# Where VectorE computes the activations of h among the weight residuals of a mixture-of-experts loop

## The diff under test

VectorE's order in the expert loop; the two other engines' orders, the instructions and their number stay. Both calls of `swiglu` stand two residuals earlier; `h_lo_out(0)` too, while `h_lo_out(1)` and `x_lo_out` stay at the end.

```diff
-                lo(0, 1, 2, 3, 4, 5, 6, 7, 8, 9, 10, 11, 12, 13)
+                lo(0, 1, 2, 3, 4, 5, 6, 7, 8, 9, 10, 11)
                 swiglu(0)
-                lo(14, 15, 16, 17)
+                lo(12, 13, 14, 15)
                 h_lo_out(0)
-                lo(18, 19, 20, 21)
+                lo(16, 17, 18, 19)
                 swiglu(1)
-                lo(22, 23)
+                lo(20, 21, 22, 23)
                 h_lo_out(1)
                 x_lo_out(b + 1)
```

## The program it belongs to

```python
def expert_block(args):
    e, rows = args
    xb = xt[rows]
    gu = xb @ w_gu[e] + b_gu[e]                 # 128x1024 @ 1024x2048
    gate = jnp.minimum(gu[:, ::2], SWIGLU_LIMIT)
    lin = jnp.clip(gu[:, 1::2], -SWIGLU_LIMIT, SWIGLU_LIMIT)
    glu = gate * jax.nn.sigmoid(gate * SWIGLU_ALPHA)
    return ((lin + 1.0) * glu) @ w_down[e] + b_down[e]   # 128x1024 @ 1024x1024
```

## Where the time went without the edit

| | before |
|---|---|
| time, median of 3 | 1859.05 us (1858.64 to 1861.97) |
| the profiled execution: time, span | 1861.24 us, 1859.5 us |
| PE busy | 1719.8 us (92%) |
| DVE busy | 1535.9 us (83%) |
| ACT busy | 1191.4 us (64%) |
| weight residuals, line 1247, both buffers | 840 of 1220 ns |
| blocks (copies of `sel_c`, line 611) | 35 |
| two activations of one half 0, start of line 1259 | 1001.74 and 1038.74 us |

### Its profile

The page is one execution under the profiler, slowest core; times in us unless marked ns, Lnnn a source line. Parts: engine busy times, 40 slices in busy tenths (PEclk is TensorE's granted clock), DMA queues, the critical chain, the costliest instruction groups (busy, mean ns, idle before and its releaser), DMA issues.

```text
span 1859.5 us, 24375 instructions
## 1 busy us (share of the span) xinstructions
PE 1719.8 (92%) x7558; PEld 1354.8 (73%) x7558; DVE 1535.9 (83%) x1747; ACT 1191.4 (64%) x1441; POOL 226.4 (12%) x242
## 2 busy tenths in 40 slices
PE   6999779995999999999999999999999999999977
PEld 5877557543777777777777777777777777777746
DVE  3599574316999999999999999999999999999843
ACT  3322474121777787777777877777777777777652
POOL 0000000001211211121111111211111111111100
PEclk9999888996999999999999999999999999999989
DMA  8112111642999999949999395799999999999621
GB/s 287 61 45 91 45 46 68 237 167 90 319 359 375 376 362 361 379 138 328 355 381 367 110 349 207 266 366 362 378 368 366 365 377 369 361 369 373 237 57 45
DMA packets 133569, 491.13 MB, mean 264 GB/s; under 512 B 6692, under 2 KB 7332, under 8 KB 133478
## 3 DMA queue, kind: packets, MB, share of 16 engines
q1 hardware_dynamic: 121110, 445.02, 63.3%
q0 software_dynamic: 11856, 43.52, 8.9%
q10 hardware_dynamic: 576, 2.23, 0.4%
HBM read 464.54 MB, written 26.21 MB: 264 GB/s over the span
## 4 chain that ended last, share of the span: by engine, by line
PE 58%; DVE 23%; issue 12%; ACT 4%; DMA 1%; POOL 0%; DVEq 0%; SPq 0%; POOLq 0%; ACTq 0%
PE ps L1320 55%; DVE UTr L1247 8%; DVE X L1264 3%; DVE X L1259 2%; DVE R1r L1247 2%; DVE X L1260 2%; ACT R2r L870 2%; PE ps L1559 2%; DVE X L1269 1%; DVE Xr L1253 1%; PE ps L1584 1%; DMA sum_rows<-X 0%; DMA X<-in_x 0%; DVE mx L1053 0%; PE ps L1329 0%
## 5 line engine op out<-in xcount | busy, mean ns | idle before, releaser
L1247 DVE TENSOR_TENSOR UTr<-ring,R2r 128x1024 fp32r<-128x1024 f32 x560 | 653.9, 1220 | 46.2 <-ACT R2r L870 37.1
L1320 PE MATMUL ps<-R2r,R4r 128*128 128x512 f32 x1960 | 640.2, 396 | 4.7 <-DVE UTr L1247 4.7
L870 ACT ACTIVATE R2r<-ring 128x1024 fp32r<-128x1024 f32 x560 | 573.5, 1056 | 89.7 <-PE ps L1320 88.8
L1320 PE MATMUL ps<-UTr,R4r 128*128 128x512 f32 x1120 | 438.6, 392 | 0.0
L1320 PEld LDWEIGHTS ps<-R2r,R4r 128*128 128x128 f32 x1960 | 366.6, 189 | 90.8 <-DVE Xr L1253 11.3
L1320 PE MATMUL ps<-R1r,R4r 128*128 128x512 f32 x1400 | 386.3, 390 | 0.0
L1247 DVE TENSOR_TENSOR R1r<-ring,R1r 128x1024 fp32r<-128x1024 f32 x280 | 333.1, 1220 | 7.3
L870 ACT ACTIVATE R1r<-ring 128x1024 fp32r<-128x1024 f32 x280 | 287.7, 1052 | 31.0 <-PE ps L1320 31.0
L1320 PEld LDWEIGHTS ps<-R1r,R4r 128*128 128x128 f32 x1400 | 262.8, 188 | 55.4
L1320 PEld LDWEIGHTS ps<-UTr,R4r 128*128 128x128 f32 x1120 | 210.9, 188 | 45.7
L611 POOL CAST sel_c<-sel_tab 128x128 fp32r x35 | 86.0, 2458 | 654.2 <-PE ps L1320 654.2
(11 more groups left out here) (235 smaller groups left out, 1582.0 us busy)
## 6 DMA issues: line engine op xcount, KB each, us to landing
ring<-in_w_gate_up SPq DMA_DIRECT2D x128, 2048.0 KB, 12.0
ring<-in_w_down SPq DMA_DIRECT2D x64, 2048.0 KB, 10.2
ring<-in_w_in SPq DMA_DIRECT2D x9, 2048.0 KB, 8.9
ring<-in_w_o SPq DMA_DIRECT2D x2, 2048.0 KB, 7.9
ring<-in_w_ple_gate SPq DMA_DIRECT2D x2, 2048.0 KB, 12.8
X<-in_x SPq DMA_DIRECT2D x4, 512.0 KB, 6.8
ring<-in_w_attn_out SPq DMA_DIRECT2D x1, 2048.0 KB, 7.7
ring<-in_w_conv_out SPq DMA_DIRECT2D x1, 2048.0 KB, 7.7
```

The source lines that it names most:

```text
L870: nc.scalar.activation(w_hi[p % NB], raw_piece(p), ACT.Copy).then_inc(hi_ready, 1)
L1247: nc.vector.tensor_tensor(w_lo[p % NB], raw_piece(p), w_hi[p % NB].bitcast(F32), ALU.subtract).then_inc(lo_ready, 1)
L1320: return nc.tensor.matmul(o, a, b, start=start, stop=stop, **kw)
```

## Timing with the edit

Slower: a run takes 0.97% more time than it did.

| | before | after |
|---|---|---|
| time, median | 1858.91 us (1858.64 to 1861.97) | 1878.11 us (1877.1 to 1878.58) |
| ratio to before, 95% interval | | 1.0097 (1.0085 to 1.0109) |
| span of the profiled execution | 1859.5 us | 1875.3 us |
| low part of x (L1236), the one ahead of the loop to the last | 463.4 to 1759.7: 1296.3 us | 462.3 to 1774.6: 1312.3 us |
| one block, first activation to the next | 37.00 us | 37.47 us |

The kernel became slower by 0.97%, 18 us by the ratio. In the two profiled executions, whose spans differ by 15.8 us, it lies in the expert loop: from the low part of x that VectorE computes ahead of the loop to the one at the loop's end they differ by 1312.3 - 1296.3 = 16.0 us. That is 0.47 us for each of the 34 steps from one block to the next.

The account below looks back on a forecast made before the run. Bound: TensorE from piece 20, then VectorE's first activation through the low part of h's second half. 17.10 + 0.04 + 12.43 + 2.65 + 4.54 + 0.68 + 0.06 = 37.50 us; 17.5 us more over 35 blocks, 1876.5 us (1867 to 1883).

Parts of the forecast that it names:

- The time and its sum: Expert loop: one block's cycle through TensorE and VectorE sums to 37.50 us, 0.50 more than before; 1876.5 us in all.
- The wait of 1.14 us disappears: TensorE's wait for the second activation goes as both activations end about 1.8 us earlier; 40 us if nothing else bound.
- its rival: TensorE's last down pieces don't stall on the low part of h's second half: 1819 us; faster by over 0.2%, 0.09.
- Which move costs: VectorE's order: activations gain 1.8 us, but two more residuals before the low part of h's second half take 2.27 us.
- ScalarE and the loads keep ahead: Expert loop: ScalarE's sigmoids and high parts, and the loads, should keep ahead in the new order; no size given.

## Looking back

### Why the prediction was right, and in which step it was not

**The main cause.** The change made each step from one block of the expert loop to the next 0.47 us longer (37.47 against 37.00 us). The loop's cycle goes through TensorE from weight piece 20 to the end of the first gate/up half, then through everything VectorE has in its order between the first activation and the low part of h's second half, for which TensorE waits ahead of piece 20. Before the change the way into it was residual 13, which waited for ScalarE's high part of piece 13, and this one for piece 7 to be used. Moving the first activation ahead of residuals 12 and 13 put one residual more into this cycle (1.13 us) and the bias matmuls (0.44), and took out only ScalarE's high part of piece 13 (1.10). With the first activation moved alone the kernel took 1877.83 us, as long as with both moves (1878.11); with the second moved alone it took 1860.35 us beside 1860.7 before. With the wait ahead of piece 20 taken out of the changed order, by the low part of h's second half two residuals earlier, it took 1806.44 us.

**The time and its sum: right.** Forecast were 1876.5 us (1867 to 1883) and 37.50 us a block; measured are 1878.11 and 37.47. Term by term, from the trace after: TensorE from piece 20 to the end of the bias matmuls 17.08 us (forecast 17.10); to the activation 0.03 (0.04); first activation, eight residuals and one low part 12.43 (12.43); second activation 2.65 (2.65); four residuals 4.54 (4.54); the low part and the hand-over 0.74 (0.74). The sum held because it closed the cycle through the last wait of the stretch, and didn't stop at the wait that disappears. The forecast counted 35 blocks at 0.50 us, 17.5 us; the traces show 34 steps at 0.47 us, 16.0 us, for the first block has no block ahead of it. The medians differ by 19.2 us, and the profiled executions by 15.9 us (1861.24 and 1877.1). What of this lies between the traces and the medians isn't located; the runs of before alone spread over 3.3 us (1858.64 to 1861.97). So the last 1.6 us between 1876.5 and 1878.11 say nothing for or against the sum.

The Trainium skill, PSUM — Partial Sum Buffer, section "Engine vs sequencer instructions", calls the queues of ScalarE and VectorE strict FIFO, first in, first out. The trace after the change agrees: ScalarE had the high part of piece 12 out at 1004.24 (start 1003.18, 1.06 us), and yet VectorE sat idle until 1005.00 behind the wait of the activation that stood first, 0.86 us in each block. In this idle time residual 12 could have run, had it stood ahead of the activation.

**The wait of 1.14 us disappears: right, but it was under-priced.** TensorE's wait for the second activation is gone, and a wait of 1.72 us for the low part of h's second half stands ahead of piece 20, as the forecast's sum had it; its rival, that the last down pieces don't stall there, is out. The forecast put the removal of the 1.14 us at 40 us if nothing else bound, 1819 us. With the changed order and the low part of h's second half two residuals earlier in it, nothing else did bind, and the kernel took 1806.44 us: 1.54 us a block (37.00 - 35.46). A TensorE wait costs more than the idle time shown beside it, as matmuls overlap each other: they last 0.39 us and start 0.23 us apart. In the changed kernel the wait of 1.72 us cost 2.01 us (37.47 - 35.46), 0.3 more. In the kernel before 1.54 us stood beside 1.14, 0.4 more; a part of this, about 0.15 us, is the small wait ahead of piece 20, where no idle time was shown at all: it started 0.05 us late, and its first matmul held the next one up by another 0.1.

The Trainium skill, Trainium Kernel Development and Optimization, section "Performance Expectations", says that matmul busy time is a bad measure of the distance to the roofline, because matmuls are pipelined. The traces agree: over the same 34 steps and the same 5578 matmuls TensorE was busy for 1219.0 of 1258.4 us in the kernel before, 39.4 us short, and yet the kernel without waits took 1205.8 us for them, 52.6 us less.

**Which move costs: wrong.** The forecast told the loss as two moves against each other: the first activation's start wins 1.8 us for both activations, and the four residuals between the second and the low part of h's second half, two more than before, lose 2.27. So told, the first move alone should gain and the second alone lose. It was the other way: +17 us for the first alone, none for the second alone. The four residuals are no loss in themselves, since two of them only changed sides with the second activation. Both numbers are right, but both belong to the first move: the first activation starts 1.8 us sooner behind the bias matmuls (0.03 us behind them in place of 1.81), and the two residuals that it jumped over, 2.27 us, now have to be done between it and the low part. So the right count is residuals between the first activation and the low part: ten before, twelve after.

**The best of the three places tried lies between the two: not forecast.** With both activations one residual earlier, the kernel took 1851.25 us, 0.5% less than before. Behind residual 13 the first activation waits for ScalarE's high part of piece 13, which itself waits for piece 7 to be used; behind residual 12 it waits for the high part of piece 12 and so for piece 6. That comes 1.38 us sooner, and one residual more in the stretch costs 1.13: the cycle is 36.74 us (VectorE's last activation instruction, L1269, at 999.72 and 1036.46). Ahead of residual 12 the next piece can't be won, since the activation needs the bias matmuls: behind residual 12 it started 0.45 us after they ended, and ahead of it VectorE waits 0.86 us for them with nothing to do.

**ScalarE and the loads keep ahead: right.** Neither ScalarE's high parts nor a load stands in the chain of after within a block, and ScalarE's wait for the gate values, ahead of its sigmoids, fell from 153.3 us to 24.4 in all.

### What to carry to other kernels

In an engine's written-out order, count what stands between the point where the cycle enters it and the point where it leaves, here the first activation and the low part of h's second half. Moving a step ahead within that stretch only moved the other engine's wait to another place. Moving the entry ahead brings the work that it jumps over into the cycle, and it pays only as long as what the entry waits for comes sooner by more than that work: 1.38 against 1.13 us for one residual here, 1.80 against 2.27 for two. When a wait of 1 us is to be removed, look which one stands behind it, and price both by starts of matmuls, not by the idle time.

### What was not expected of the hardware

GpSimd's copy of the bias selector (L611) took 2442 ns (median) before and 689 after, with the same 128x128 elements. In all six kernels its length goes with what VectorE does. Before and after, the timeline of GpSimd:

```profile
1011.96 2.44 POOL L611 CAST sel_c<-sel_tab 128x128 fp32r x1 [18.73 <-PE ps L1320]
```

```profile
1016.98 0.69 POOL L611 CAST sel_c<-sel_tab 128x128 fp32r x1 [18.71 <-PE ps L1320]
```

Before, the copy ends at 1014.40, and VectorE's unbroken run of residuals ended at 1014.25 (1009.63 + 4.62). After, it ends at 1017.67, and the run ended at 1017.51 (1015.16 + 2.35). With only the second activation moved, VectorE was in the activation, which reads PSUM, when the copy came, and the copy took 0.29 us:

```profile
1010.32 0.29 POOL L611 CAST sel_c<-sel_tab 128x128 fp32r x1 [18.71 <-PE ps L1320]
```

With only the first moved it took 2.94 us (1017.92 to 1020.86, the run of residuals over at 1020.71). With both moved by one residual in place of two it took 1.10 us, and in the changed order with the low part of h's second half moved up it took 0.69 us; both ended 0.16 us after the run. So the copy is held while VectorE's residuals, which have both inputs in SBUF, follow each other, and ends about 0.15 us after the last of them. The Trainium skill, SBUF — State Buffer, section "Who interferes with whom", has this rule: a VectorE instruction with two SBUF inputs contends with a GpSimd instruction that reads SBUF. That the two share a port is the page's explanation; the runs show only the times. No cost of it shows: the copy is needed in the next block, and the kernel with the longest copy and the one with a copy of 0.69 us took 1877.83 and 1878.11 us.

In the kernel with the low part of h's second half moved up, GpSimd's indirect DMA of the output rows (L601) took 9417 ns (median) where the kernel before had 1605. The loop was TensorE's all the same; what makes it longer isn't shown.
